# Moving operands that are only stationary by 64 bytes in SBUF, in a kernel of two transformer blocks

**Trace summary.** The page is one execution under the profiler, slowest core; times in us unless marked ns, Lnnn a source line. Parts: engine busy times, 40 slices in busy tenths (PEclk is TensorE's granted clock), DMA queues, the critical chain, the costliest instruction groups (busy, mean ns, idle before and its releaser), DMA issues.

```text
span 2702.7 us, 46044 instructions
## 1 busy us (share of the span) xinstructions
PE 2525.1 (93%) x17246; PEld 2216.8 (82%) x17246; DVE 1595.2 (59%) x2386; ACT 1326.6 (49%) x2127; POOL 582.2 (22%) x430
## 2 busy tenths in 40 slices
PE   6999999999899996999999999997999899989997
PEld 5877898887689985875899799786898699758986
DVE  3655676567477755664777465435665544455445
ACT  3434565444547643445466445444544554455444
POOL 1111333210023322110233233020231232012311
PEclk8999999999999997999999999999999899999999
DMA  8575455546145553465556556562366466524663
GB/s 273 175 233 188 149 179 185 181 145 217 36 154 171 179 163 101 149 196 179 170 157 187 185 184 200 160 184 93 115 188 192 145 181 195 163 83 130 186 200 116
DMA packets 332944, 450.52 MB, mean 167 GB/s; under 512 B 28192, under 2 KB 207392, under 8 KB 332768
## 3 DMA queue, kind: packets, MB, share of 16 engines
q1 hardware_dynamic: 332400, 446.58, 52.8%
q0 software_dynamic: 368, 1.57, 0.2%
HBM read 446.99 MB, written 1.05 MB: 166 GB/s over the span
## 4 chain that ended last, share of the span: by engine, by line
PE 86%; DVE 7%; ACT 4%; issue 2%; DMA 1%; POOL 1%; SPq 1%; DVEq 0%; ACTq 0%; POOLq 0%
PE S L925 28%; PE S L916 23%; PE G L925 14%; PE G L916 9%; PE TB L978 2%; PE S L1007 2%; PE G L867 1%; PE G L1045 1%; ACT pp L1318 1%; DVE wlo L672 1%; ACT whi L666 1%; PE TB L891 1%; PE G L1030 1%; DVE nmx L1795 1%; PE S L1115 1%
## 5 line engine op out<-in xcount | busy, mean ns | idle before, releaser
L672 DVE TENSOR_TENSOR wlo<-raw,whi 128x1024 fp32r<-128x1024 f32 (+4 forms) x630 | 796.4, 1274 | 748.3 <-ACT whi L666 744.3
L666 ACT CAST whi<-raw 128x1024 fp32r<-128x1024 f32 (+2 forms) x776 | 771.7, 1008 | 754.0 <-PE S L916 280.8
L925 PE MATMUL S<-hhi,whi 128*128 128x256 f32 x1952 | 547.0, 280 | 4.1 <-issue 2.4
L925 PE MATMUL S<-hhi,wlo 128*128 128x256 f32 x1952 | 546.7, 280 | 0.0
L925 PE MATMUL S<-hlo,whi 128*128 128x256 f32 x1952 | 546.6, 280 | 0.0
L672 POOL TENSOR_TENSOR wlo<-raw,whi 128x1024 fp32r<-128x1024 f32 (+3 forms) x146 | 335.8, 2300 | 788.8 <-ACT whi L666 788.1
L925 PEld LDWEIGHTS S<-hhi,whi 128*128 128x128 f32 x1952 | 367.1, 188 | 5.7 <-issue 5.1
L925 PEld LDWEIGHTS S<-hlo,whi 128*128 128x128 f32 x1952 | 367.8, 188 | 0.1
L925 PEld LDWEIGHTS S<-hhi,wlo 128*128 128x128 f32 x1952 | 366.9, 188 | 0.0
L925 PE MATMUL G<-hhi,whi 128*128 128x256 f32 x1088 | 305.5, 281 | 1.9 <-issue 1.8
L925 PE MATMUL G<-hlo,whi 128*128 128x256 f32 x1088 | 304.8, 280 | 0.0
(11 more groups left out here) (336 smaller groups left out, 4227.9 us busy)
## 6 DMA issues: line engine op xcount, KB each, us to landing
raw<-in_ffn_wi SPq DMA_DIRECT2D x352, 256.0 KB, 3.5
raw<-in_w_up SPq DMA_DIRECT2D x264, 256.0 KB, 3.5
modw<-in_w_mod SPq DMA_DIRECT2D x192, 256.0 KB, 4.9
raw<-in_w_in SPq DMA_DIRECT2D x192, 256.0 KB, 3.0
raw<-in_ffn_wo SPq DMA_DIRECT2D x160, 256.0 KB, 3.5
raw<-in_w_down SPq DMA_DIRECT2D x120, 256.0 KB, 3.3
raw<-in_a_wqkv SPq DMA_DIRECT2D x72, 256.0 KB, 2.9
raw<-in_w_o SPq DMA_DIRECT2D x48, 256.0 KB, 3.3
```

The costliest lines, as they stand in the source:

```text
L666: act.copy(whi[:, n0 % SPLIT, z, w], raw[:, n0 % RAW, z, w]).then_inc(hi_done, 1)
L672: eng.tensor_tensor(wlo[:, n0 % SPLIT, z, w], raw[:, n0 % RAW, z, w], whi[:, n0 % SPLIT, z, w].bitcast(F32), ALU.subtract)\
L925: mm = pe.matmul(out_[:, m * T:(m + 1) * T], w, x, start=first and c == 0 and m == 0 and z == 0, stop=last and c == kc - 1 and z == len(te ...
```

**Starting point.**

| | us |
|---|---|
| median of 3 runs | 2702.24 |
| lowest, highest | 2700.51, 2708.99 |
| the profiled execution's own time | 2704.51 |
| its span in the profile | 2702.7 |
| TensorE matmul busy | 2525.1 (93%) |
| TensorE weight load busy | 2216.8 (82%) |
| VectorE busy | 1595.2 (59%) |
| ScalarE busy | 1326.6 (49%) |
| GpSimd busy | 582.2 (22%) |
| mean granted TensorE clock | 0.971 |

**Computes.**

```python
D_MODEL, SEQ, CTX_LEN, DEPTH, D_FF = 1024, 256, 256, 2, 2816

def conv_ffn(h, lp):                     # first stack
    u = h @ lp["w_up"]
    ...
    return (jax.nn.silu(a) * v) @ lp["w_down"]

def swiglu(x, wi, wo):                   # second stack, twice in a layer
    gate, up = jnp.split(x @ wi, 2, axis=-1)
    return (jax.nn.silu(gate) * up) @ wo

def layer(x, xc, ...):                   # first stack
    h = modulate(x, lp["g_norm1"], sh1, sc1)
    proj = h @ lp["w_in"]                # 1,952 columns and the gates
    ...                                  # three mixers, branches, w_o
    x = x + gt2 * conv_ffn(modulate(x, lp["g_norm2"], sh2, sc2), lp)

def second_block(x, p, ...):
    for i in range(DEPTH):
        h = h + 0.5 * rms_norm_2(swiglu(...), g[1])
        y = dilated_mixer(hn, ...) if i % 3 == 0 else window_gqa_mixer(hn, ...)
        h = h + rms_norm_2(y, g[3])
        h = h + 0.5 * rms_norm_2(swiglu(...), g[5])
        e = p[i] @ ple_proj[i]
        h = h + rms_norm_2(e * jax.nn.sigmoid(rms_norm_2(h, g[6]) @ ple_gate[i]), g[7])
```

**Change tried.** Operands that are only ever loaded as stationary move by 64 bytes (`SHIFT`, 16 floats): `crT`, the two parts of the feed-forward product (`b1_fhi`, `b1_flo`, `b2_fhi`, `b2_flo`), and `b2_phi`, `b2_plo`. The norm's and the branches' result, until now always `hhi`, `hlo`, goes to `rhi`, `rlo`, 64 bytes apart from them in the same regions, for the stages `qkv`, `pgate` and `wo1`; for `in`, `gates` and `up`, which stream it in part or in whole, it stays in `hhi`, `hlo`. Room comes from the pad before the weights and from the small tile `mx`, whose uses go to `nmx` and to a spare column of `ssq`.

```diff
+SHIFT = 16
...
-        ssq = sb("ssq", [P, 2, 3])
+        ssq = sb("ssq", [P, 2, 4])
...
-        mx = sb("mx", [P, 8])
...
-        sb("align_weights", [P, 24])
...
-        sb("align_operands", [P, 16])
+        sb("align_operands", [P, SHIFT])
-            ("xn", 0, [P, NT, D], F32), ("gtB", NT * D, [P, D], F32), ("crT", 0, [P, 2, 5, T], F32R),
+            ("xn", 0, [P, NT, D], F32), ("gtB", NT * D, [P, D], F32), ("crT", SHIFT, [P, 2, 5, T], F32R),
...
-        ybuf, hlo, probT0 = region(KD * T, [("ybuf", 0, [P, NT, D], F32), ("hlo", 0, [P, KD, T], F32R), ("probT0", 0, [P, KD, T], F32)])
-        hhi, probT1 = region(KD * T, [("hhi", 0, [P, KD, T], F32R), ("probT1", 0, [P, KD, T], F32)])
+        ybuf, hlo, rlo, probT0 = region(KD * T + SHIFT, [("ybuf", 0, [P, NT, D], F32), ("hlo", 0, [P, KD, T], F32R),
+                                                         ("rlo", SHIFT, [P, KD, T], F32R), ("probT0", 0, [P, KD, T], F32)])
+        hhi, rhi, probT1 = region(KD * T + SHIFT, [("hhi", SHIFT, [P, KD, T], F32R), ("rhi", 0, [P, KD, T], F32R),
+                                                   ("probT1", 0, [P, KD, T], F32)])
...
-             ("b1_fhi", o1["gT"], [P, NF, T], F32R),
-             ("b1_flo", 0, [P, NF, T], F32R),
+             ("b1_fhi", o1["gT"] + SHIFT, [P, NF, T], F32R),
+             ("b1_flo", SHIFT, [P, NF, T], F32R),
...
-             ("b2_phi", 2048, [P, 2, T], F32R),
-             ("b2_plo", 2048 + 2 * T, [P, 2, T], F32R),
+             ("b2_phi", 2048 + SHIFT, [P, 2, T], F32R),
+             ("b2_plo", 2048 + 2 * T + SHIFT, [P, 2, T], F32R),
...
-             ("b2_fhi", 0, [P, NF, T], F32R),
-             ("b2_flo", NF * T, [P, NF, T], F32R)])
+             ("b2_fhi", SHIFT, [P, NF, T], F32R),
+             ("b2_flo", NF * T + SHIFT, [P, NF, T], F32R)])
...
+        def by_rows(st):
+            return (hhi, hlo) if st.wide else (rhi, rlo)
...
             if st.kind == "br":
-                return hhi, hlo
+                return rhi, rlo
...
-                elif st.kind in ("in", "qkv", "pgate"):
+                elif st.kind == "in":
                     product(st, hhi, hlo, False)
+                elif st.kind in ("qkv", "pgate", "wo1"):
+                    product(st, rhi, rlo, False)
...
-                                                                  ALU.add, ALU.max, mx[:, m + j:m + j + 1]))
+                                                                  ALU.add, ALU.max, nmx[:, m + j:m + j + 1]))
```

More of the change, by code:

```diff
@@ L1157, in _ @@
                           .then_inc(extra_done[b], 1)
-                elif st.kind == "wo1":
-                    product(st, hhi, hlo, False)
                 elif st.kind == "wo2":
@@ L1251, in _ @@
                         act.wait_ge(turned_done, st.nt + c // 2 + 1)
-                        src, dst = turned_banks(st)[c // 2][:, c % 2 * T:(c % 2 + 1) * T], hhi[:, c, :]
+                        src, dst = turned_banks(st)[c // 2][:, c % 2 * T:(c % 2 + 1) * T], by_rows(st)[0][:, c, :]
                         if by_residue(st):
@@ L1600, in head_rows @@
                             yield
-                    dve.tensor_copy(mx[:, 0:1], mhalf[:, 0:1]).then_inc(rows_ready, 1)
+                    dve.tensor_copy(ssq[:, 0, 3:4], mhalf[:, 0:1]).then_inc(rows_ready, 1)
             def row_mean(st, t):
@@ L1629, in _ @@
             dve.memset(ones[:, :], 1.0).then_inc(ones_set, 1)
-            dve.memset(mx[:, :], 0.0).then_inc(ffn_done, 2)
+            dve.memset(ssq[:, :, 3:4], 0.0).then_inc(ffn_done, 2)
             dve.memset(silz[:, :, 0:MOD_W - 2], 0.0).then_inc(silz_done, 1)
@@ L1694, in _ @@
                         dve.wait_ge(hhi_done, 2 * st.nt + c // 2 * 2 + 2)
-                        src, dst = turned_banks(st)[c // 2][:, c % 2 * T:(c % 2 + 1) * T], hlo[:, c, :]
-                        hi = hhi[:, c, :].bitcast(F32)
+                        src, dst = turned_banks(st)[c // 2][:, c % 2 * T:(c % 2 + 1) * T], by_rows(st)[1][:, c, :]
+                        hi = by_rows(st)[0][:, c, :].bitcast(F32)
                         if by_residue(st):
@@ L1712, in _ @@
                     mod_columns(st, 1)
-                    dve.tensor_copy(mx[:, 0:1], mhalf[:, 0:1]).then_inc(bank_free[0], 1)
+                    dve.tensor_copy(ssq[:, 0, 3:4], mhalf[:, 0:1]).then_inc(bank_free[0], 1)
                 elif st.kind == "in":
@@ L1757, in _ @@
                         dve.wait_ge(bank_free[g % 2], st.u + g // 2 + 1)
-                    dve.tensor_copy(mx[:, 0:1], mhalf[:, 0:1]).then_inc(opnd_dve, 4)
+                    dve.tensor_copy(ssq[:, 0, 3:4], mhalf[:, 0:1]).then_inc(opnd_dve, 4)
                 elif st.kind == "rope2":
@@ L1806, in _ @@
                                                                   mask[:, s % 2, m0:m0 + width], 1.0, first,
-                                                                  ALU.add, ALU.max, mx[:, m + j:m + j + 1]))
+                                                                  ALU.add, ALU.max, nmx[:, m + j:m + j + 1]))
                                 step.settle()
-                                dve.tensor_scalar(nmx[:, m:m + 2], mx[:, m:m + 2], -float(DH) ** -0.5, None, ALU.mult).then_inc(max_done, 1)
+                                dve.tensor_scalar(nmx[:, m:m + 2], nmx[:, m:m + 2], -float(DH) ** -0.5, None, ALU.mult).then_inc(max_done, 1)
                         if 2 <= s < n + 2:
@@ L1832, in _ @@
                     dve.wait_ge(pair_free, pair0 + len(pairs_))
-                    dve.tensor_copy(mx[:, 0:1], mhalf[:, 0:1]).then_inc(bank_free[0], 1 + st.pad)
+                    dve.tensor_copy(ssq[:, 0, 3:4], mhalf[:, 0:1]).then_inc(bank_free[0], 1 + st.pad)
                     if not st.mod:
-                        dve.tensor_copy(mx[:, 1:2], mhalf[:, 0:1]).then_inc(bank_free[1], 1 + st.pad)
+                        dve.tensor_copy(ssq[:, 1, 3:4], mhalf[:, 0:1]).then_inc(bank_free[1], 1 + st.pad)
                 elif st.kind == "br":
@@ L1898, in _ @@
                     if st is last1:
-                        dve.tensor_copy(mx[:, 0:1], mhalf[:, 0:1]).then_inc(gtb_free, 1)
+                        dve.tensor_copy(ssq[:, 0, 3:4], mhalf[:, 0:1]).then_inc(gtb_free, 1)
                 elif st.kind == "up" and st.conv:
```

**After the run.** The kernel needs nearly the same time, 0.15% less.

| | before | after |
|---|---|---|
| median, us (20 runs each) | 2703.07 | 2699.92 |
| lowest, highest | 2700.51, 2708.99 | 2697.58, 2703.12 |
| span of the profiled execution | 2702.7 | 2696.7 |
| TensorE matmul busy | 2525.1 | 2520.5 |
| mean granted TensorE clock of the profiled execution | 0.971 | 0.967 |

The ratio of the times is 0.9985, with a 95% interval of 0.9978 to 0.9992: faster by 2 to 6 us, some 3 to 4 us most likely. The two profiled executions stand 6.0 us apart, which is more than the medians do.

What follows compares the result with a forecast made beforehand. The prediction took TensorE to bound the kernel wherever the change acts; of at most 3,048 x 18.9 = 58 us it took a third, 20 us, giving 2682 us. The range ran from 2640 to 2735 us.

Steps and rivals of the forecast that it cites:

- TensorE bounds the stages with the change: Wherever the change acts, TensorE is busy throughout 1762 to 1850 at clock 1.00; VectorE and ScalarE work 35 and 39 of 88 us.
- the relative address of the loaded and the streamed operand: In 512-column row products, it may set how often the next load's reads clash with the present stream's; sign left open.
- a clash of reads: In row products, the next load's reads clashing with the present stream's may be the 19 ns excess, at most 58 us.
- a third of the excess over one pass of the stream: Row products take 233.3 ns against an estimated 214.4 for one pass; a third of that excess goes, 20 us.
- 3,048 with 512 columns: Count of row products affected, loaded tile now at the weights' place modulo 128 bytes; 711 us in all at 233.3 ns.
- what each product gains or loses lands in the time: Where the change acts, TensorE being busy throughout, each product's gain or loss reaches the kernel time; at most 58 us.
- The other side: Row products clash more often at equal places, each growing by 10 ns, 30 us, to 2733 us; slower by over 0.3%: 0.27.
- three cases: Whole kernel's time: faster by over 0.3% 0.49, within 0.3% 0.24, slower by over 0.3% 0.27.

**Why the prediction was right in direction and far off in size.**

The main cause of the measured outcome: the four feed-forward operands came to lie at distance 0 from the weights modulo 256 bytes, which shortened the pitch (from one start to the next) of 1,848 products from 233.3 to 226.8 ns, 12 us; some 8 us of gain were given back, together with a lower granted clock in the stages behind the down stages (those that multiply the feed-forward product by its weights). With those four operands moved alone the kernel gained the same, 2698.87 against 2703.43 us; with all of the change but them it gained nothing, 2703.98 against 2703.43.

Point by point:

- That TensorE bounds the stages with the change, so that the pitch of its products sets their length: right. The down stages themselves shrank by the pitch times the count, 65.55 to 63.85 us for one of them.
- That the relative address of the loaded and the streamed operand sets part of the pitch of 233.3 ns: right. Row products (activation loaded, 512 weight columns streamed) took 226.8, 228.9, 232.4 and 233.3 ns at four distances. It is the distance and not the place: 0 gave 226.7 to 226.9 ns with the weights at 0, 64 and 128 modulo 256 bytes, by the addresses in the code. That a clash of reads is behind it was the prediction's guess, and no run shows it. The Trainium skill, "SBUF — State Buffer", section "Who interferes with whom", gives TensorE two independent read ports, one for the moving operand and one for the weight load. Had that independence held at every address, the distance wouldn't matter and the time would have stayed at 2703 us; the measurements differ from it, by 6.5 ns of 233 for these products.
- That a third of the excess over one pass of the stream would go, about 6.6 ns of 18.9: so it came for the feed-forward products (6.5 ns measured), not for the others. No row stood behind the third, so this agreement is luck.
- The step that failed first is the count: "3,048 with 512 columns" were taken to be at equal places, on the word of the change and modulo 128 bytes. Only the 1,848 feed-forward products and 48 others (`b2_phi`, `b2_plo`) came to distance 0 modulo 256; 1,056 with the norm's and branches' result stood 128 bytes off modulo 256 and won 0.9 ns or nothing. That is 1,056 x 5.6 = 6 us less than forecast. With these operands moved to distance 0 modulo 256 as well, the kernel took 2688.13 against 2702.28 us, and the products in question 226.7 ns.
- The step that failed for more is the first one of the sum, "what each product gains or loses lands in the time"; the sum has no term for the clock. The down stages did win what their products won, 11.6 us between the two profiled executions, but the stretches behind them lost 7.8. Between one down stage and the next, with identical work, the kernel went from 129.19 us at granted clock 1.00 to 131.14 us at 0.97, and a 32.30 us stretch at 0.96 became 34.00 us at 0.90. Behind a down stage TensorE pauses and then has only small products for some microseconds; there the clock can fall from 2.4 to 1.2 GHz, and in the changed kernel it is still at the lower level in the next stage's dense products, where 512-column products start 0.43 us apart instead of 0.23. The mean clock of the whole kernel was 0.972 or 0.971 before and 0.967 after. With the feed-forward operands moved alone it was 0.968; with them alone left out, 0.970. In all, the four layouts with down products near 226.8 ns had 0.965 to 0.968, the four with 232 ns or more (in one of them partly 229.0) 0.970 to 0.972.
- The other side, slower because equal places clash more often, did not come for row products but is true of the other form: with everything at distance 0 the transposed product (weights loaded, 256 columns of the activation streamed) rose from 117.8 to 120.0 ns and the kernel took 2712.30 us against 2702.28, at a mean clock of 0.965.

Twenty microseconds were forecast and 3 to 4 came: about 6 of the difference were never won, about 8 were won and given back, and what is left, 2 to 3 us, no run here assigns. Of its three cases the prediction had held a gain of over 0.3% the likeliest, at 0.49; the one that came is a time within 0.3% of the kernel before, at 0.24.

What stays open is why the clock falls. The runs show that the mean clock does so in each of the four layouts whose down products run at 226.8 ns, and that moving the feed-forward operands is enough for it (0.968 against 0.971, in eleven runs). They don't show it stretch by stretch: with the feed-forward operands left out, a stretch behind an unshortened down stage took 130.80 us at 0.99 and the last one 35.00 at 0.86, where the kernel before has 129.19 at 1.00 and 32.30 at 0.96, and with everything at distance 0 one behind a shortened stage kept 1.00. Nor do they tell whether it is the time at which the pause falls, or the denser work ahead of it. Open as well is why a distance of 128 or 192 gives two values.

**What to carry to other kernels.**

Where a stream of weight loads and matmuls sits above its column time, measure the pitch at several relative addresses of the two operands, and over at least 256 bytes: the best place can differ by form (0 for 512 streamed columns here, 192 for 256), and lengthening a region that lies between the two moves everything behind it: here two regions that grew by 64 bytes each moved operands whose own offsets the change left alone from 64 to 192. Compute the addresses of both operands and take the remainder before believing a comment on alignment. Count a gain inside a bound stage as won only once the stages behind it, and the mean over several executions, are seen to run at the same granted clock.

**What the runs showed of the hardware.**

- The distance from the weights to the activation in SBUF, modulo 256 bytes, changes the pitch of float32r products in a dense stream at granted clock 1.00. With the activation loaded and 512 columns of the weights streamed: 226.8 ns at 0, 233.3 at 64, 232.4 or 233.3 at 128, 229.0 or 233.4 at 192. With the weights loaded and 256 columns of the activation streamed: 120.0 ns at 0, 117.8 at 64, 113.3 or 117.8 at 192. Only multiples of 64 bytes were tried.
- At distance 0 the long row stages have the same pitch, to 1 ns. At 192 one up stage ran at 113.3 ns and another, with the same code and addresses, at 117.8; the executions of that layout spread over 16 us (2670.91 to 2686.79), those with all stationary-only operands at 0 over 4.
- The best pitch of the 512-column products, in streams of weight loads and products, is 226.7 ns. The Trainium skill, "TensorE: Matmul & The Clock Gate", section "Back-to-back issue gap", gives N / 2.4 + 2.5 ns for isolated products at the upper clock level, an estimate of 216 ns for 512 columns, and about 131 ns for 512 columns in a sustained stream of loads and products. The float32r rows here are above both.
- A stretch with identical work took 129.19 us at granted clock 1.00 in one layout, 131.14 at 0.97 in another, and 130.80 at 0.99 in a third. The mean clock was 0.965 to 0.968 in the four layouts whose down products run at 226.8 ns and 0.970 to 0.972 in the other four.
